# Causal attention: filler products and convolution tiles at other steps, the convolution's norm at step 19, two buffers exchanged

## The diff under test

The 64 pieces of the first filler are spread over steps 0 to 11 (six in each of the first eight, four in each of the next four) where they took steps 0 to 7 with eight in each. The second filler begins at step 17 with four pieces a step, where it began at step 13 with three. The convolution's four tiles move from steps 5 to 8 to steps 7, 8, 10 and 12, the memory turns from steps 9 and 10 to 13 and 14. The convolution's sum of squares moves from the end of step 10 to step 19, right behind that step's scores, and what hangs on it (`SUM_STEP + 1` and so on) moves along; the values product that waits for all four scaled tiles is that of `SUM_STEP + 3`, where it was `SUM_STEP + 4`. Two of the attention's squares on ScalarE move from steps 20 and 21 to 23 and 24. The buffers of memory keys and memory values exchange their places, as the convolution's result now lives longer in the old place of the keys.

```diff
-        kxT, vx = at("kxT", 69696, [P, KT, MEM]), at("vx", 61504, [P, MT, D])
+        kxT, vx = at("kxT", 61504, [P, KT, MEM]), at("vx", 69696, [P, MT, D])
...
-        STAT_STEP, CONV_STEP, MEM_STEP, SUM_STEP, KX_STEP = 3, 5, 9, 10, 13
-        KX_N = [3] * 20 + [4]
+        STAT_STEP, MEM_STEP, KX_STEP, SUM_STEP = 3, 13, 17, 19
+        MID_N = [6] * 8 + [4] * 4
+        CONV_STEPS = (7, 8, 10, 12)
+        KX_N = [4] * 13 + [3] * 4
...
             if s < KX_STEP:
-                return middle[8 * s:8 * s + 8]
+                o = sum(MID_N[:s])
+                return middle[o:o + sum(MID_N[s:s + 1])]
             o = sum(KX_N[:s - KX_STEP])
             return late[o:o + KX_N[s - KX_STEP]]
...
-                if CONV_STEP + 1 <= s < CONV_STEP + 5:
-                    conv_square(s - CONV_STEP - 1)
+                if s - 1 in CONV_STEPS:
+                    conv_square(CONV_STEPS.index(s - 1))
...
-                if s in (20, 21, 29):
-                    att_square((20, 21, 29).index(s))
+                if s in (23, 24, 29):
+                    att_square((23, 24, 29).index(s))
...
-                if CONV_STEP <= s < CONV_STEP + 4:
-                    conv(s - CONV_STEP)
+                if s in CONV_STEPS:
+                    conv(CONV_STEPS.index(s))
...
+                if s == SUM_STEP:
+                    pe.wait_ge(conv_sq, 4)
+                    pe.wait_ge(o_taken, 4)
+                    for j in range(ST):
+                        for ct in range(4):
+                            for qs in QUARTERS:
+                                o = (ct % 2) * S + j * P + qs.start
+                                mm = pe.matmul(bank[3][qs, j:j + 1], stage[:, ct // 2, o:o + 32], ones[:, 0:1],
+                                               start=ct == 0, stop=ct == 3)
+                    mm.then_inc(conv_ss, 1)
                 if s == KX_STEP:
                     low_all("mem")
                 x_pieces(item_pieces(s))
...
                         pe.wait_ge(o_taken, ph - 1)
-                        if s == SUM_STEP + 4:
+                        if s == SUM_STEP + 3:
                             pe.wait_ge(conv_q, 4)
...
-                if s == SUM_STEP:
-                    pe.wait_ge(conv_sq, 4)
-                    pe.wait_ge(o_taken, 2)
...
```

More of the change, by code:

```diff
@@ L521, in program @@
         early, middle, late = pieces("bg"), pieces("cg", "xin"), pieces("kx")
-        STAT_STEP, CONV_STEP, MEM_STEP, SUM_STEP, KX_STEP = 3, 5, 9, 10, 13
-        KX_N = [3] * 20 + [4]
+        STAT_STEP, MEM_STEP, KX_STEP, SUM_STEP = 3, 13, 17, 19
+        MID_N = [6] * 8 + [4] * 4
+        CONV_STEPS = (7, 8, 10, 12)
+        KX_N = [4] * 13 + [3] * 4
+        assert sum(MID_N) == len(middle) and len(MID_N) <= KX_STEP
+        assert all(sum(MID_N[:CONV_STEPS[ct]]) >= 32 + 8 * ct + 8 for ct in range(4))
         assert sum(KX_N) == len(late) and KX_STEP + len(KX_N) == 2 * ST * PER_GROUP + 2
```

## The program it belongs to

```python
u = rmsnorm(h, norm_mix_pre)
proj = u @ w_in                       # bg, cg, xin, q, kc, vc, ksl, vsl, kw, vw, gates
y_conv = bg * conv3(cg * xin, conv_w)         # causal, one filter of 3 taps per channel, 512 channels
for i in range(4):                            # blocks of 128 queries, 8 heads of 64, 2 key groups
    p_s = masked_softmax(qb @ ks.T * scale)   # all earlier keys
    p_w = masked_softmax(qb @ kw.T * scale)   # window of 512: all earlier keys too
    o[i] = g0 * o_c + g1 * (p_s @ vs) + g2 * (p_w @ vw)    # o_c: compressed keys, done before
mixed = concatenate([rmsnorm(y_conv, norm_conv_out), rmsnorm(y_att, norm_attn_out)])
h = h + rmsnorm(mixed @ w_out, norm_mix_post)
mn = rmsnorm(mem, norm_mem)
kx, vx = split(mn @ w_kv_x)           # used by the cross-attention that follows
```

## Where the time went without the edit

| | |
|---|---|
| time, median of 3 | 1746.09 us (1743.78 to 1747.82) |
| profiled execution: time, span | 1746.39 us, 1744.7 us |
| PE busy | 1664.7 us (95%) |
| DVE, ACT, POOL busy | 647.1, 666.7, 734.4 us |
| granted TensorE clock, mean | 0.986 |

### Profiler output for the unedited kernel

How to read it: one execution, slowest core, us unless ns; L and a number is a source line. 1 busy time by engine, 2 the same in 40 slices (tenths; PEclk the granted TensorE clock), 3 DMA queues, 4 the chain that set the end, 5 groups by cost and what they waited for, 6 DMA issues and landing times. The chain is left out here.

```text
span 1744.7 us, 22697 instructions
## 1 busy us (share of the span) xinstructions
PE 1664.7 (95%) x8699; PEld 1324.8 (76%) x8699; DVE 647.1 (37%) x1189; ACT 666.7 (38%) x1005; POOL 734.4 (42%) x639
## 2 busy tenths in 40 slices
PE   6989899979999999999998989999999999999999
PEld 5767678757678888878877767677778888888887
DVE  6432765262333101101147454554556331313131
ACT  4223577263244233222234424433564431313130
POOL 5223333453143444454434534323445344444443
PEclk9999899999999999999999999999999999999999
DMA  5243202242032332343222324222254323232321
GB/s 174 75 145 82 73 26 77 82 145 73 25 97 67 123 104 76 97 145 97 85 86 65 103 81 139 78 82 77 74 193 163 97 73 97 97 97 97 97 97 48
DMA packets 155308, 166.07 MB, mean 95 GB/s; under 512 B 14413, under 2 KB 116928, under 8 KB 155200
## 3 DMA queue, kind: packets, MB, share of 16 engines
q1 hardware_dynamic: 147584, 151.21, 27.1%
q10 hardware_dynamic: 7616, 13.41, 2.1%
HBM read 155.69 MB, written 9.30 MB: 95 GB/s over the span
## 5 line engine op out<-in xcount | busy, mean ns | idle before, releaser
L808 POOL TENSOR_TENSOR w_low<-raw,w_high 128x512 fp32r<-128x512 f32 x505 | 672.5, 1364 | 892.1 <-ACT w_high L952 891.7
L952 ACT CAST w_high<-raw 128x2048 fp32r<-128x2048 f32 (+1 forms) x128 | 241.2, 1884 | 254.1 <-PE bank L2324 239.6
L2329 PE MATMUL bank<-xT_high,w_high 128*128 128x512 f32 (+1 forms) x672 | 249.6, 376 | 0.0
L2330 PE MATMUL bank<-xT_low,w_high 128*128 128x512 f32 (+1 forms) x672 | 249.1, 376 | 0.0
L2320 PE MATMUL bank<-w_high,hid_high 128*128 128x512 f32 x432 | 172.6, 400 | 0.3 <-ACT w_high L952 0.3
L2321 PE MATMUL bank<-w_high,hid_low 128*128 128x512 f32 x432 | 170.8, 395 | 0.0
L2333 PE MATMUL bank<-xT_high,w_low 128*128 128x512 f32 (+1 forms) x672 | 157.0, 375 | 1.7 <-POOL w_low L808 1.7
L2241 PE MATMUL bank<-xT_high,w_high 128*128 128x512 f32 (+1 forms) x360 | 152.2, 423 | 3.7 <-DVE xT_low L1544 3.2
L2329 PEld LDWEIGHTS bank<-xT_high,w_high 128*128 128x128 f32 x672 | 127.6, 190 | 22.4
L2330 PEld LDWEIGHTS bank<-xT_low,w_high 128*128 128x128 f32 x672 | 127.6, 190 | 22.4
L2243 PE MATMUL bank<-xT_high,w_low 128*128 128x512 f32 (+1 forms) x360 | 142.2, 395 | 0.0
(11 more groups left out here) (429 smaller groups left out, 2551.9 us busy)
## 6 DMA issues: line engine op xcount, KB each, us to landing
raw<-in_w_in SPq DMA_DIRECT2D x33, 1024.0 KB, 5.0
raw<-in_w_down SPq DMA_DIRECT2D x26, 1024.0 KB, 5.0
raw<-in_w_gate_up SPq DMA_DIRECT2D x44, 512.0 KB, 5.0
raw<-in_w_up SPq DMA_DIRECT2D x16, 1024.0 KB, 5.3
raw<-in_w_kv_x SPq DMA_DIRECT2D x8, 1024.0 KB, 5.2
raw<-in_w_out SPq DMA_DIRECT2D x8, 1024.0 KB, 5.0
gate_dram<-qbuf ACTq DMA_DIRECT2D x20, 256.0 KB, 2.0
sg<-gate_dram ACTq DMA_DIRECT2D x6, 768.0 KB, 5.3
```

Source lines behind the costliest of these rows:

```text
L808: ins = pool.tensor_tensor(low[:, cs], full[:, cs], high[:, cs], ALU.subtract)
L952: own.tell(act.copy(split_slot(c, wh), split_slot(c, raw)), wh_done)
L2329: pe.matmul(ps[:, t0:t1], ch[:, k, cs], xh[:, k, t0:t1], start=q == 0, stop=False)
L2330: pe.matmul(ps[:, t0:t1], ch[:, k, cs], xl[:, k, t0:t1], start=False, stop=False)
```

## Expected

TensorE was taken to bound attention steps with filler, VectorE and ScalarE those without. Terms of -3.5 us gained, +7 us stall and +2 us lowered clock gave +5.5 us: 1751 us predicted, range 1742 to 1758.

## Measured

The kernel now needs 0.58% more time.

The changed kernel takes 1757.5 us (median of 4, 1755.27 to 1758.19) where the kernel before, on the same chip, takes 1744.93 us, 12.6 us less (the two medians alone give a ratio of 1.0072). The ratio on record, by which all kernels here are compared, is 1.0058, with a 95% interval of 1.0045 to 1.0072: slower by 0.6%, or some 10 us. The profiled execution took 1758.19 us, its span is 1756.5 us, 11.8 us longer than that of before. PE is busy for 1667.8 us (95%), DVE, ACT and POOL for 639.0, 666.5 and 731.5 us, and the mean granted clock is 0.983.

The account below looks back on a forecast made before the run.

Parts of the forecast that it names:

- Steps 12 to 16, now without filler: Attention steps left bare by the change: some 6 us waiting, 2 to 4 us lowered clock, a gain of 3 to 4 us.
- the 12 us that were to be recovered: Steps 8 to 12 before the change: 6.6 us TensorE idling plus 5 to 6 us slower products, about 12 us recoverable.
- A new stall of 7 us: Values product of step 22 waits for all four scaled tiles: 13.4 us from step 21's scores, TensorE there after 6 us.
- 2 to 3 us of lowered clock behind the stall: After the stall at step 22's values product: slower TensorE products costing 2 to 3 us, entered as 2 us.
- The sum: Whole kernel: -3.5 us for the bare steps, +7 us stall, +2 us lowered clock, +5.5 us in all.
- Strongest way to the other side: GpSimd's queue no obstacle and bare steps filling better: 8 us gained, 1738 us; chance of faster 0.17.
- all 6.6 us for which TensorE idled: About steps 8 to 12 before the change: TensorE's idle time, counted in full within the 12 us recoverable.

## Afterwards

### Why the prediction was right in its mechanism and short in its sum

The changed kernel takes 1.0058 times the time of the kernel before. The main cause is the order of two instruction queues at step 21. There the weight split of a key chunk now stands in front of the low halves of the convolution on GpSimd, and its cast in front of their high halves on ScalarE, while the values product of step 22 waits for tiles that need those halves. TensorE stood still for 7.75 us. With the two queues reordered and nothing else, the wait was 1.49 us and the time 1750.68 us, a ratio of 1.0024: 0.0034 of the time, or 5.9 us, hung on the order.

The second cause, nearly as large, is where the convolution's sum of squares was put in step 19: ahead of the filler, behind a wait of 0.84 us. With it behind the filler (and the queues reordered) the time was 1745.0 us, a ratio of 0.9991 (0.9982 to 1.0000): another 0.0033, or 5.8 us, and the loss is gone.

To split the 11.8 us by which the span of the changed kernel's trace is longer, take the start of the scores of the same step in both traces and add what the changed kernel still has to do by then: 0.705 us for a piece of the first filler (eight take 5.64 us), 0.36 us for one of the second, 1.2 us for the sum of squares, 1.06 us for the product that spreads its result. The lead is how much earlier the changed kernel starts these scores, less what it owes.

| to the scores of step | before, us | changed, us | owed, us | lead of the changed kernel, us | won or lost since, us |
|---|---|---|---|---|---|
| 8 | 200.04 | 187.99 | 16 pieces, 11.3 | +0.8 | |
| 17 | 247.71 | 235.06 | 12 pieces and both products, 6.6 | +6.1 | +5.3 |
| 19 | 254.07 | 242.12 | 10 pieces and both products, 5.9 | +6.1 | 0 |
| 20 | 257.02 | 252.22 | 9 pieces and one product, 4.3 | +0.5 | -5.6 |
| 22 | 262.91 | 261.43 | 7 pieces, 2.5 | -1.0 | -1.5 |
| 23 | 265.86 | 272.97 | 6 pieces, 2.2 | -9.3 | -8.3 |
| end of attention | 302.23 | 313.48 | none | -11.3 | -2.0 |

Point by point:

- *Steps 12 to 16, now without filler, would still hold 6 us of waiting and 2 to 4 us of lowered clock, and 3 to 4 us would be gained.* Right in kind, under-sized: 5.3 us were won up to the scores of step 17. The waits in steps 12 to 17 add up to 5.6 us (0.27, 2.00, 2.30, 0.17, 0.87), as forecast. The clock cost less: from 215 to 231 us it is 0.89 with 11.69 us of products, an estimated 1.3 us. Of the 12 us that were to be recovered this leaves 12 - 5.6 - 1.3 = 5.1 us, where the terms of the forecast themselves (12 less 8 to 10) give 2 to 4 us and not 3 to 4.
- *A new stall of 7 us at the values product of step 22, 13.4 us from the scores of step 21.* Right: 7.75 us, and 13.8 us from those scores (258.14 us) to the product (271.92 us).
- *2 to 3 us of lowered clock behind the stall.* Right: 8.3 + 2.0 us are lost from step 22 on, of which the wait is 7.75 us, so about 2.5 us are left for the clock. The twelve filler products behind the stall took 2.73 us (274.13 to 276.86 us) where the twelve ahead of it took 1.52 us (262.06 to 263.58 us).
- *The sum: 3.5 us gained, 7 us of stall and 2 us of clock lost, 5.5 us in all.* This is the step that failed. It has no term for the convolution's sum of squares, whose move to step 19 was put at nothing without a reason. At its new place step 19 lost 5.6 us: the 0.84 us wait, an idle gap of 2.44 us before its last product, and products at the lower clock until 253.4 us. In steps 20 and 21 another 1.5 us went, 0.89 us of them to the wait for the inverse roots and some 0.5 us to scores still at the lower clock. Without these 7.1 us, if the losses simply add up, the changed kernel's span would have been 11.8 - 7.1 = 4.7 us longer than before, near the forecast of 5.5 us. That 1757.5 us still lies within the range, 0.5 us under its upper end, is owed to the width of the range.
- *Strongest way to the other side: GpSimd's queue is no obstacle and the bare steps gain 8 us.* The queue was one: the order on GpSimd alone took the wait from 7.75 to 3.48 us, ScalarE's from 3.48 to 1.49 us. The bare steps gained 5.3 us.

One reading behind the forecast was wrong too. It took all 6.6 us for which TensorE idled from step 8 to step 12 in the kernel before as the price of steps without filler. Almost half of it belonged to the convolution's norm, whose sum stood in step 10 and whose spreading product in step 11:

```profile
217.83 1.23 PE L2517 MATMUL bank<-ones,stage 128*32 128x1 f32 x128 [1.58 <-DVE share L1744]
...
226.32 1.12 PE L2522 MATMUL bank<-conv_scale,ones 128*128 128x512 f32 x2 [1.49 <-DVE conv_scale L1692]
```

These two waits went along with the sum, and are 0.84 and 0.89 us at steps 19 and 20. So the 5.3 us are not the filler's alone: the sum and its two waits left that stretch as well, and the two shares were not separated.

Of the gap inside step 19 only this is settled: it is not the burst of 128 small products alone that makes it, since the same burst behind the filler ran in 1.24 us without one, as it had in the kernel before (1.23 us), and it is not the larger part of the price, since with the queues reordered and the sum in four parts there was no gap, and still a clock of 0.80 from 245 to 262 us and a ratio of 1.0020. The Trainium skill ("Runtime: NRT & Kernel Launch", Instruction fetch mechanics) says that instructions arrive in blocks of 256 over a DMA queue of the engine's own, fetched while the block before is executed. Between 243 and 250 us the changed kernel's trace has two packets in an instruction queue, and that of the kernel with the sum behind the filler one; whether a late block made the gap was not shown. Nor was it separated whether the full clock of that last kernel comes from the wait that it avoids or from the larger products that now run ahead of the sum.

### What to carry to other kernels

When work is moved to another step, look on every engine at what stands in front of it in that step's queue, not only at whether the step has room: here 5 us of GpSimd work in front of 2.6 us of needed work stopped TensorE for 7.75 us, and two lines in another order gave 5.9 us back. Put a short product that has to wait for another engine behind the filler of its step rather than ahead of it, so that the wait is over when it comes: here that took 5.8 us off, and the clock stayed up. When the idle time of a stretch is counted as recoverable, see first which of its waits will move along with the work that is moved: here 3.1 of 6.6 us did. The whole change came out level with the kernel before (0.9991) once the queues were reordered and the sum stood behind the filler.

### What the runs showed of the hardware

In step 19 the lowered clock cost more than the wait ahead of it. Behind 0.84 us of waiting, 128 products of one column and 2.44 us of idling, the filler's products of 256 columns started 0.21 us apart (248.05 and 248.26 us) where they start 0.12 us apart a few microseconds later (253.67 and 253.79 us): 256 columns in 0.21 us are 1.2 in a nanosecond, the 1.2 GHz level; the others are 2.1 in a nanosecond, the 2.4 GHz level. From the filler of step 19 through the scores of step 20 it took 5.9 us (247.46 to 253.38 us), where the same sequence in step 21 took 3.3 us (258.77 to 262.06 us): 2.6 us for the clock, against 0.84 us of waiting. The Trainium skill ("TensorE: Matmul & The Clock Gate", What's actually happening) puts it as "the default state is throttled, and activity releases the throttle". The trace agrees so far as it goes: the clock is 0.80 from 245 to 262 us, around that step, and 1.00 in the same window where the sum follows the filler.

A short wait by itself did not lower the clock. Behind the wait of 0.89 us in step 20 of the changed kernel, and behind that of 1.49 us in step 22 with the queues reordered, the next scores took 0.70 us, their time at the full clock.

Shortening the stall paid little at first and more at the end. With the wait at step 22 cut from 7.75 to 3.48 us the scores behind it still took 1.23 us, and the time fell by a ratio of 0.0011; at 1.49 us they took 0.70 us, and it had fallen by 0.0034.

Fewer products with wider weights were not cheaper. With the queues reordered, 32 instructions with weights of 128 columns took 3.70 us at a granted clock of 1.00, and 4.95 us in the other order, where the clock fell to 0.50 while they ran; 128 instructions with weights of 32 columns took 1.24 us at a granted clock of 1.00.
